# The pool branch of an encoder's mixing stage: three passes of high and low parts in place of full-precision matmuls

## The chip, the cores and the metric

The kernel runs on one core of a Trainium2 chip. The metric is the time in microseconds that the device takes for one execution; smaller is better. The engines are called TensorE (PE in the profile; its weight loads are PEld), VectorE (DVE), ScalarE (ACT), GpSimd (POOL) and SyncE (SP, which here only issues DMAs).

## The reference

The kernel computes one encoder layer for two sequences of 1024 tokens with 1024 channels, in float32. Of the layer, the mixing stage matters here: a projection of the normalized input gives q, k, v, a swish gate, a pooling input p (512 channels) and two gates; the retention branch and the pooling branch are merged, and an output projection and a gated MLP follow. The pooling branch:

```python
for gi, w in enumerate((2, 4, 8, 16)):          # four groups of 128 channels
    pg = p[..., gi * 128:(gi + 1) * 128]
    ...                                         # centred window mean over w tokens
    outs.append(mean - pg)
pooled = jnp.stack(outs, axis=2)
branch_b = jnp.einsum('bsgi,gio->bsgo', pooled, w_pool_grp).reshape(b, s, D_MODEL)
branch_b = branch_b * pool_scale
merged = sigmoid(gate_a) * branch_a + sigmoid(gate_b) * branch_b
```

Per sequence these are four products of a 1024x128 pooled input with 128x256 weights.

## The kernel before

The two sequences go one after the other through the regions mix, out, mid and ffn. The mix region runs four pairs of heads (`pr` 0 to 3), so there are eight pairs in all. A pair takes the weights of its projections in eleven blocks of 128x1024: 0 to 3 are q, k, v, 4 is the pooling input P, 5 the swish gate of head 0 (GS0), 6 gate A (GA0), 7 gate B (GB0), and 8 to 10 the same three of head 1. Each block arrives by DMA in one of two buffers `w_raw`; ScalarE copies it into a reduced-precision high part (`split`, L1383, into `w_split`), GpSimd subtracts that from the block to get the low part (`remainder`, L1813), and TensorE multiplies in three passes (high x high, high x low, low x high; `unit`, L883, six matmuls of 128x512 per step of the inner dimension). A next block into the same buffer waits for the remainder two blocks before it.

There is no planner: each engine's list of instructions is written out by hand, and semaphores (the tallies such as `kd_done`) order them between engines. Within a pair, TensorE's list is: unit P, unit GS0, the turns of q and k, `products(0)` (L1282, keys times values for the states), `scores`, unit GA0, `outputs(0)` (L1306 and L1307), unit GB0 with `products(1)` put in at its step 2, `outputs(1)`, `branch_b(0)`, unit GS1 with the turn of the normed output of head 0 (L1118) at its step 2, unit GA1, the turn of head 1, unit GB1, `branch_b(1)`. Units wait only for their own parts of the weights and for a free PSUM slot; `products(h)` waits for `kd_done`, `outputs(h)` for the scores (`pt_done`) and the states, the turn for `retn_done`.

VectorE's list around the change is, for head 1: `decayed_k` (two instructions, kdp, L2393, written once outputs(0) has left kdp free), `decayed_q` (two, L2401), `states` (14, L2420), `scores` (L2430); then for head 0 `statistics` of outputs(0), `aggregate` (its last result is veps, L2447), `centred` (L2453) and `normed` (L2459), which needs the power that GpSimd takes of veps (grs, L1817).

`branch_b(h)` (L1310 to L1321) is the product in question: two matmuls of 128x512 on float32 operands, the weights `wpool` (128x256, both heads) and `poolU` (the pooled input of 128x1024, made by VectorE early in the pair). The program issues two matmuls; the trace records four. It waits for `pool_step` and `wpool_in`. VectorE's `branch_b` (L2486) reads the result.

Three more places are touched. In SBUF `poolU` lies at 196.0625 KiB, `wpool` at 202.125, the decay tables `dec` at 200.125 and the keys `kT` at 180. In the third pair of the first sequence GpSimd runs `out_unit_sums` behind remainders 2, 5, 8 and 10, four sums of 128x512 each time (L1889 to L1894). In the last pair of a sequence ScalarE and GpSimd start on the weights of the next regions: `piece_high` and `piece_low` (L1462, L1857) split the first weight pieces of the MLP, `out_high` and `out_low` (L1481, L1883) those of the output projection, which TensorE takes in 28 steps (`out_product`, L970) right behind the last `branch_b`; piece 0 goes to `f_w_first`, at 180 KiB.

Of the kernel before, what the change touches and what calls it, by code (L numbers as in the profile page):

```python
# [204 lines left out]
def encoder_program(nc, x, xt, vec, conv, w_ada, w_in, decay_f, decay_b, w_pool, w_out, w_up, w_down, consts, y):  # L205
    ctx = ExitStack()
    with ctx:
# [3 lines left out]
        def sem(name):  # L211
            return ctx.enter_context(nc.semaphore(name))
# [8 lines left out]
        def at(name, kib, shape, dt=F32):  # L221
            return nc.alloc_sbuf_tensor_at(name, shape, dt, offset=FIXED + int(kib * 1024))
# [44 lines left out]
        dec = at("dec", 200.125, [P, 4, P])  # L267
        wpool = at("wpool", 202.125, [P, 256])


# [47 lines left out]
        def tally(name, setup=0, **per):  # L318
            return Tally(sem(name), setup, **per)
# [33 lines left out]
        table_args = sem("table_args")  # L353
        sil_tanh = sem("sil_tanh")

# [56 lines left out]
        cent_done = tally("gn_centred", 0, mix=2)  # L412
        retn_done = tally("gn_done", 0, mix=2)
        th_done = tally("tanh_swish", 0, mix=2)
        sw_done = tally("swish_done", 0, mix=2)
# [456 lines left out]
        def _(pe):  # L872
# [368 lines left out]
            for seq in range(N_SEQ):  # L1241
                merged, merged_t, rot, v_sb, tokb, kdp, qdT, qT = mix_buffers[seq]
                pre = ("swap", 0, 0) if seq else first
                for pr in range(PAIRS):
# [65 lines left out]
                    def branch_b(h):  # L1310
                        slot = slot_of(where, f"BB{h}")
                        if h == 0:
                            pe.wait_ge(*cent_done.at(where, 1))
                        else:
                            pe.wait_ge(*sw_done.at(where, 2))
                        pe.wait_ge(*pool_step.at(where, 8))
                        pe.wait_ge(*wpool_in.at(where, 16))
                        for b in range(2):
                            ins = pe.matmul(ps[:, slot, b * HALF:(b + 1) * HALF], wpool[:, h * P:(h + 1) * P],  # L1319
                                            poolU[:, b * HALF:(b + 1) * HALF], start=True, stop=True)  # L1320
                        ins.then_inc(full[slot].sem, 1)  # L1321
# [57 lines left out]
        def _(act):  # L1379
# [203 lines left out]
            act.wait_ge(vec_in, 16)  # L1583
            act.activation(sil_raw[:, :], vecT[:, R_C:R_C + 2 * KC], ACT.Tanh, scale=0.5).then_inc(sil_tanh, 1)
            for t in range(4):
# [33 lines left out]
            for seq in range(N_SEQ):  # L1619
# [11 lines left out]
                for pr in range(PAIRS):  # L1631
# [26 lines left out]
                    split(where, 8)  # L1658
                    tanh_half(where, "GA0", bufB, ta_done)
                    act.wait_ge(*filled(where, "GA0"))  # L1660
                    split(where, 9)
                    act.wait_ge(*ga_done.at(where, 1))
                    tanh_half(where, "GB0", bufB, tb_done)
                    act.wait_ge(*filled(where, "GB0"))
                    split(where, 10)
# [7 lines left out]
                    if pr == PAIRS - 1:  # L1673
                        act.wait_ge(*filled(where, "SC1"))
                        piece_high(("ffn", seq, 0), 0)
                        act.wait_ge(*filled(where, "O1"))
                        piece_high(("ffn", seq, 0), 1)
                        out_high(out, 0)
                        out_high(out, 1)
# [15 lines left out]
                act.wait_ge(*filled(("mix", seq, PAIRS - 1), "BB1"))  # L1695
                for q in range(2, 4):
                    piece_high(where, q)
# [110 lines left out]
        def _(pool):  # L1808
# [110 lines left out]
            for seq in range(N_SEQ):  # L1919
# [8 lines left out]
                for pr in range(PAIRS):  # L1928
                    where = ("mix", seq, pr)
                    for i in range(3 if seq and pr == 0 else 2, N_MIX):  # L1930
                        remainder(where, i)
                        if i in (9, 10):
                            h = i - 9
                            pool.wait_ge(*veps_done.at(where, h + 1))
                            inverse_root(grs[:, :], veps[:, :]).then_inc(grs_done.sem, 1)
                        if seq == 0 and pr == 2 and i in (2, 5, 8, 10):
                            out_unit_sums((2, 5, 8, 10).index(i))
                    if pr < PAIRS - 1:
                        for i in range(2):
                            remainder(("mix", seq, pr + 1), i)  # L1940
                mid, out = ("mid", seq, 0), ("out", seq, 0)
                where = ("ffn", seq, 0)
                for q in range(2):
                    piece_low(where, q)
                for m in range(5):
                    out_low(out, m)
                for q in range(2, 4):
                    piece_low(where, q)
# [37 lines left out]
        def _(dve):  # L1986
# [215 lines left out]
            dve.wait_ge(const_in, 16)  # L2202
            dve.wait_ge(sil_tanh, 1)
            dve.scalar_tensor_tensor(sil_raw[:, :], sil_raw[:, :], 1.0, vecT[:, R_C:R_C + 2 * KC], ALU.add,
# [84 lines left out]
            step(dve.scalar_tensor_tensor(small[:, 0, :], logit, -1.0, logit, ALU.mult, ALU.max))  # L2289
            dve.wait_ge(table_act, 1)  # L2290
            step(dve.tensor_scalar(small[:, 2, :], small[:, 1, :], 2.0, None, ALU.add))
# [25 lines left out]

            dve.wait_ge(table_act, 2)
            dve.tensor_scalar(pairT[:, :, T_DK:T_DK + 4], pairT[:, :, T_DK:T_DK + 4], K_SCALE, None, ALU.mult)
# [421 lines left out]
```

## Time and profile before

| what | value |
|---|---|
| median of 3 timed runs | 2669.09 us (2669.01 to 2669.43) |
| profiled execution | 2670.42 us, span 2668.6 us |
| granted TensorE clock over the span | 0.993 |
| TensorE busy | 2617.0 us, 98% of the span |
| VectorE, ScalarE, GpSimd busy | 59%, 37%, 47% |
| matmuls of the pool branch, L1319 | 64 records, 593 ns each on average |

The page comes from one execution; its span runs from the first to the last instruction, and the execution's own time holds some 2 us around it. Matmuls are pipelined and overlap in the records, so the distance from start to start tells what one costs, not its recorded length. In the rows, a time in brackets is idle time of the engine just before the instruction, with what ended it. Rows of a timeline merge neighbouring instructions of one line (x2 is two of them).

### The profile page before, as it was taken

The numbers are of one execution on the slowest core, as the hardware profiler recorded it, in microseconds if no ns is written. First come the engines' busy times: TensorE is split into PE (matmuls) and PEld (weight loads), VectorE is DVE, ScalarE is ACT, GpSimd is POOL, SyncE is SP. The second block draws the span as 40 slices with busy tenths as digits, with TensorE's granted clock in tenths as the row PEclk, the third lists the DMA queues.
The fourth block names the chain that finished last, engine by engine and source line by source line (L and its number), as shares of the span: only waits on it lengthen the run. The fifth ranks groups of instructions, "written<-read, shape, count | busy, mean of one in ns | idle before, by whom it ended". The sixth has DMA issues, their size and how long they took to land.

```text
span 2668.6 us, 32272 instructions
## 1 busy us (share of the span) xinstructions
PE 2617.0 (98%) x12220; PEld 2135.3 (80%) x12220; DVE 1582.7 (59%) x2055; ACT 986.7 (37%) x1430; POOL 1262.9 (47%) x844
## 2 busy tenths in 40 slices
PE   7999999999999999999999999999999999999998
PEld 4787888888777888878878888888877788888886
DVE  3663657376787666675848373645768655546434
ACT  5111111114554555555621111111246554544443
POOL 1221143226367777745652212122453877775645
PEclk9999999999999999999999999999999999999998
DMA  8415133314225444487641212121240333234764
GB/s 327 151 37 199 48 124 103 93 34 148 75 81 177 166 150 154 166 318 254 188 135 39 81 32 75 42 85 48 80 146 24 111 114 108 87 108 165 220 195 147
DMA packets 296345, 335.76 MB, mean 126 GB/s; under 512 B 15872, under 2 KB 189312, under 8 KB 294144
## 3 DMA queue, kind: packets, MB, share of 16 engines
q1 hardware_dynamic: 293312, 323.22, 37.4%
q10 hardware_dynamic: 2880, 10.49, 1.1%
q8 instruction: 98, 1.61, 0.3%
q14 instruction: 55, 0.45, 0.1%
HBM read 258.15 MB, written 75.50 MB: 125 GB/s over the span
## 4 chain that ended last, share of the span: by engine, by line
PE 88%; DVE 5%; ACT 2%; issue 1%; DMA 1%; POOL 1%; SPq 0%; POOLq 0%; DVEq 0%; ACTq 0%
PE ps L914 25%; PE ps L883 23%; PE ps L1075 14%; PE ps L1252 13%; PE ps L970 5%; PE ps L1307 1%; PE ps L1282 1%; PE ps L1306 1%; PE ps L1118 1%; PE ps L1319 1%; PE ps L1007 1%; ACT h_full L1504 1%; DVE sq L2060 1%; POOL y_sq L1832 1%; PE ps L1293 1%
## 5 line engine op out<-in xcount | busy, mean ns | idle before, releaser
L1857 POOL TENSOR_TENSOR f_w<-f_ring,f_w 128x512 fp32r<-128x512 f32 x434 | 597.7, 1383 | 399.4 <-ACT f_w L1462 394.1
L914 PE MATMUL ps<-hc_hi,f_w 128*128 128x512 f32 x2240 | 691.9, 390 | 6.6 <-ACT u_act L1538 3.9
L1813 POOL TENSOR_TENSOR w_split<-w_raw,w_split 128x1024 fp32r<-128x1024 f32 x88 | 223.7, 2545 | 678.0 <-ACT w_split L1383 677.9
L883 PE MATMUL ps<-h_hi,w_split 128*128 128x512 f32 x1792 | 500.8, 395 | 0.0
L914 PEld LDWEIGHTS ps<-hc_hi,f_w 128*128 128x128 f32 x2240 | 420.6, 188 | 97.1 <-ACT u_act L1538 5.2
L914 PE MATMUL ps<-hc_lo,f_w 128*128 128x512 f32 x1120 | 436.4, 390 | 0.0
L1075 PE MATMUL ps<-act_ring,f_w 128*128 128x512 f32 x1848 | 421.3, 390 | 2.5 <-DVE act_ring L2174 2.5
L1075 PEld LDWEIGHTS ps<-act_ring,f_w 128*128 128x128 f32 x1848 | 346.7, 188 | 76.0 <-issue 3.9
L883 PEld LDWEIGHTS ps<-h_hi,w_split 128*128 128x128 f32 x1792 | 332.1, 188 | 83.7 <-issue 17.2
L1462 ACT ACTIVATE f_w<-f_ring 128x512 fp32r<-128x512 f32 x434 | 269.7, 623 | 250.3 <-POOL f_ring L1867 110.0
L1252 PE MATMUL ps<-w_split,h_hi 128*128 128x512 f32 x1024 | 322.3, 396 | 4.9 <-DVE h_lo L2047 4.9
L883 PE MATMUL ps<-h_lo,w_split 128*128 128x512 f32 x896 | 276.5, 390 | 0.0
L2174 DVE TENSOR_TENSOR act_ring<-f_ring,act_ring 128x512 fp32r<-128x512 f32 x154 | 145.0, 947 | 175.9 <-ACT act_ring L1516 175.5
L914 PEld LDWEIGHTS ps<-hc_lo,f_w 128*128 128x128 f32 x1120 | 210.7, 188 | 43.9
L1252 PEld LDWEIGHTS ps<-w_split,h_hi 128*128 128x128 f32 x1024 | 192.6, 189 | 51.8 <-issue 9.7
L1252 PE MATMUL ps<-w_split,h_lo 128*128 128x512 f32 x512 | 200.4, 391 | 0.0
L883 PEld LDWEIGHTS ps<-h_lo,w_split 128*128 128x128 f32 x896 | 168.2, 188 | 35.8
L1393 ACT ACTIVATE bufB<-ps 128x1024 f32<-128x1024 f32 x32 | 32.8, 1024 | 367.9 <-PE ps L883 367.9
L970 PE MATMUL ps<-out_ring,f_w 128*128 128x512 f32 x672 | 159.3, 399 | 0.0
L1516 ACT ACTIVATE act_ring<-f_ring 128x512 fp32r<-128x512 f32 x154 | 97.1, 630 | 166.1 <-PE ps L1075 151.1
L1383 ACT ACTIVATE w_split<-w_raw 128x1024 fp32r<-128x1024 f32 x88 | 92.1, 1054 | 169.6 <-PE ps L1252 129.1
L970 PEld LDWEIGHTS ps<-out_ring,f_w 128*128 128x128 f32 x672 | 129.0, 192 | 28.9 <-issue 1.9
(210 smaller groups left out, 3233.6 us busy)
## 6 DMA issues: line engine op xcount, KB each, us to landing
f_ring<-in_w_up SPq DMA_DIRECT2D x160, 256.0 KB, 3.2
f_ring<-gated_out SPq DMA_DIRECT2D x154, 256.0 KB, 3.0
w_raw<-in_w_in SPq DMA_DIRECT2D x56, 512.0 KB, 4.1
gated_out<-gated_up SPq DMA_DIRECT2D x44, 512.0 KB, 4.0
f_ring<-down_sums SPq DMA_DIRECT2D x88, 256.0 KB, 3.0
gated_out<-t_gated SPq DMA_DIRECT2D x22, 768.0 KB, 6.3
f_ring<-in_w_down SPq DMA_DIRECT2D x66, 256.0 KB, 3.3
ada_late<-in_w_ada SPq DMA_DIRECT2D x16, 1024.0 KB, 5.4
```

The source lines that it names most:

```text
L883: ins = pe.matmul(ps[:, slot, b * HALF:(b + 1) * HALF], w[:, w_slot, col:col + P], a[:, k, b * HALF:(b + 1) * HALF], start=first and n == ...
L914: ins = pe.matmul(ps_row[:, half_of(bank)], a[:, cols], b, start=i in (0, 1, 3) and k == 0 and n == 0, stop=k == KQ - 1 and n == 2, skip_g ...
L970: ins = pe.matmul(ps_row[:, half_of(bank)], a[:, j * P:(j + 1) * P], b, start=i in (0, 1, 3) and c == 0 and o == 0, stop=c == PAIRS - 1 an ...
L1075: ins = pe.matmul(ps_row[:, half_of(bank)], a[:, j * P:(j + 1) * P], b, start=i in (0, 1, 3) and c == 0 and p == 0, stop=c == CHUNK_PAIRS ...
L1252: ins = pe.matmul(ps[:, slot, (t % 2) * HALF:(t % 2 + 1) * HALF], a[:, k, t * P:(t + 1) * P], w[:, ws, col:col + HALF], start=k == 0 and n ...
L1383: act.activation(w_hi[:, BLOCKS[where[0]][i][1], :], w_raw[:, i % 2, :], ACT.Copy).then_inc(hi_done.sem, 1)
L1393: act.activation(dst[:, :], ps[:, slot, :], ACT.Tanh, scale=0.5).then_inc(t.sem, 1)
L1462: act.activation(piece_slot(q)[:, 0, :], piece_raw(q), ACT.Copy).then_inc(piece_hi.sem, 1)
L1516: act.activation(act_of(where[1], m)[0], ring_slot(UP_LOADS + 2 * m + 1), ACT.Copy).then_inc(a_hi.sem, 1)
L1813: pool.tensor_tensor(w_lo[:, ws, :], w_raw[:, i % 2, :], w_hi[:, ws, :].bitcast(F32), ALU.subtract).then_inc(lo_done.sem, 1)
L1857: pool.tensor_tensor(piece_slot(q)[:, 1, :], piece_raw(q), piece_slot(q)[:, 0, :].bitcast(F32), ALU.subtract).then_inc(piece_lo.sem, 1)
L2174: dve.tensor_tensor(low, ring_slot(UP_LOADS + 2 * m + 1), high.bitcast(F32), ALU.subtract).then_inc(a_lo.sem, 1)
```

## The change

The pool branch's two operands are split into high and low parts, and the product is taken in three passes like the units. ScalarE copies `poolU` into `pool_hi` (over `kT`) and `wpool` into `wpool_hi` (over `dec`); GpSimd subtracts in place, `pool_lo` over `poolU` and `wpool_lo` over `wpool`. TensorE waits for both low parts in place of the pooled input and the weights, and issues six matmuls per head in place of two. Since `pool_hi` lies where `f_w_first` does, the first two MLP pieces move behind the last `branch_b`, on ScalarE and on GpSimd. One semaphore of the start (`sil_tanh`) is merged into another, and the counts of its waits follow.

```diff
@@ -266,6 +266,8 @@
         poolU = at("poolU", 196.0625, [P, S + 2 * PAD])
         dec = at("dec", 200.125, [P, 4, P])
         wpool = at("wpool", 202.125, [P, 256])
+        pool_hi, pool_lo = at("pool_hi", 180, [P, S], F32R), at("pool_lo", 196.0625, [P, S], F32R)
+        wpool_hi, wpool_lo = at("wpool_hi", 200.125, [P, 256], F32R), at("wpool_lo", 202.125, [P, 256], F32R)
 
 
         sq = [[at(f"sq{n}_{k}", kib, [P, S]) for k, kib in enumerate(places)]
@@ -351,7 +353,6 @@
         sil_step = sem("sil_step")
         table_act = sem("table_act")
         table_args = sem("table_args")
-        sil_tanh = sem("sil_tanh")
 
         x_in = [tally(f"x_in{i}", 0, first=16, swap=16) for i in range(TT)]
         x_squared = tally("x_squared", 0, first=TT, swap=TT)
@@ -411,6 +412,8 @@
         grs_done = tally("gn_rstd", 0, mix=2)
         cent_done = tally("gn_centred", 0, mix=2)
         retn_done = tally("gn_done", 0, mix=2)
+        branch_hi = tally("pool_branch_hi", 0, mix=2)
+        branch_lo = tally("pool_branch_lo", 0, mix=2)
         th_done = tally("tanh_swish", 0, mix=2)
         sw_done = tally("swish_done", 0, mix=2)
         ta_done = tally("tanh_a", 0, mix=2)
@@ -1313,11 +1316,11 @@
                             pe.wait_ge(*cent_done.at(where, 1))
                         else:
                             pe.wait_ge(*sw_done.at(where, 2))
-                        pe.wait_ge(*pool_step.at(where, 8))
-                        pe.wait_ge(*wpool_in.at(where, 16))
-                        for b in range(2):
-                            ins = pe.matmul(ps[:, slot, b * HALF:(b + 1) * HALF], wpool[:, h * P:(h + 1) * P],
-                                            poolU[:, b * HALF:(b + 1) * HALF], start=True, stop=True)
+                        pe.wait_ge(*branch_lo.at(where, 2))
+                        for n, (w, a) in enumerate(((wpool_hi, pool_hi), (wpool_lo, pool_hi), (wpool_hi, pool_lo))):
+                            for b in range(2):
+                                ins = pe.matmul(ps[:, slot, half_of(b)], w[:, h * P:(h + 1) * P], a[:, half_of(b)],
+                                                start=n == 0, stop=n == 2)
                         ins.then_inc(full[slot].sem, 1)
 
                     def turn_ret(h):
@@ -1581,7 +1584,7 @@
             for t in range(TT // 2):
                 load_x(0, t)
             act.wait_ge(vec_in, 16)
-            act.activation(sil_raw[:, :], vecT[:, R_C:R_C + 2 * KC], ACT.Tanh, scale=0.5).then_inc(sil_tanh, 1)
+            act.activation(sil_raw[:, :], vecT[:, R_C:R_C + 2 * KC], ACT.Tanh, scale=0.5).then_inc(table_act, 1)
             for t in range(4):
                 square_x(first, t)
             split(("mix", 0, 0), 0)
@@ -1657,10 +1660,16 @@
                     act.wait_ge(*filled(where, "GS0"))
                     split(where, 8)
                     tanh_half(where, "GA0", bufB, ta_done)
+                    act.wait_ge(*filled(where, "SC1"))
+                    act.wait_ge(*pool_step.at(where, 8))
+                    act.activation(pool_hi[:, :], poolU[:, 0:S], ACT.Copy).then_inc(branch_hi.sem, 1)
                     act.wait_ge(*filled(where, "GA0"))
                     split(where, 9)
                     act.wait_ge(*ga_done.at(where, 1))
                     tanh_half(where, "GB0", bufB, tb_done)
+                    act.wait_ge(*pt_done.at(where, 2))
+                    act.wait_ge(*wpool_in.at(where, 16))
+                    act.activation(wpool_hi[:, :], wpool[:, :], ACT.Copy).then_inc(branch_hi.sem, 1)
                     act.wait_ge(*filled(where, "GB0"))
                     split(where, 10)
                     act.wait_ge(*mg_done.at(where, 1))
@@ -1671,10 +1680,7 @@
                     tanh_half(where, "GA1", bufB, ta_done)
                     out = ("out", seq, 0)
                     if pr == PAIRS - 1:
-                        act.wait_ge(*filled(where, "SC1"))
-                        piece_high(("ffn", seq, 0), 0)
                         act.wait_ge(*filled(where, "O1"))
-                        piece_high(("ffn", seq, 0), 1)
                         out_high(out, 0)
                         out_high(out, 1)
                     act.wait_ge(*ga_done.at(where, 2))
@@ -1693,7 +1699,7 @@
                 mid = ("mid", seq, 0)
                 where = ("ffn", seq, 0)
                 act.wait_ge(*filled(("mix", seq, PAIRS - 1), "BB1"))
-                for q in range(2, 4):
+                for q in range(4):
                     piece_high(where, q)
                 for m in range(4, OUT_STEPS):
                     out_act_high(out, m)
@@ -1929,6 +1935,14 @@
                     where = ("mix", seq, pr)
                     for i in range(3 if seq and pr == 0 else 2, N_MIX):
                         remainder(where, i)
+                        if i == 8:
+                            pool.wait_ge(*branch_hi.at(where, 1))
+                            pool.tensor_tensor(pool_lo[:, :], poolU[:, 0:S], pool_hi[:, :].bitcast(F32),
+                                               ALU.subtract).then_inc(branch_lo.sem, 1)
+                        if i == 9:
+                            pool.wait_ge(*branch_hi.at(where, 2))
+                            pool.tensor_tensor(wpool_lo[:, :], wpool[:, :], wpool_hi[:, :].bitcast(F32),
+                                               ALU.subtract).then_inc(branch_lo.sem, 1)
                         if i in (9, 10):
                             h = i - 9
                             pool.wait_ge(*veps_done.at(where, h + 1))
@@ -1940,11 +1954,9 @@
                             remainder(("mix", seq, pr + 1), i)
                 mid, out = ("mid", seq, 0), ("out", seq, 0)
                 where = ("ffn", seq, 0)
-                for q in range(2):
-                    piece_low(where, q)
                 for m in range(5):
                     out_low(out, m)
-                for q in range(2, 4):
+                for q in range(4):
                     piece_low(where, q)
                 for m in range(5, OUT_STEPS):
                     out_low(out, m)
@@ -2200,7 +2212,7 @@
             first = ("first", 0, 0)
             dve.wait_ge(vec_in, 16)
             dve.wait_ge(const_in, 16)
-            dve.wait_ge(sil_tanh, 1)
+            dve.wait_ge(table_act, 1)
             dve.scalar_tensor_tensor(sil_raw[:, :], sil_raw[:, :], 1.0, vecT[:, R_C:R_C + 2 * KC], ALU.add,
                                      ALU.mult).then_inc(sil_step, 1)
             dve.wait_ge(sil_step, 2)
@@ -2287,7 +2299,7 @@
             dve.wait_ge(tables_in, 80)
             logit = lg[:, :, :, :].rearrange("p a b c -> p (a b c)")
             step(dve.scalar_tensor_tensor(small[:, 0, :], logit, -1.0, logit, ALU.mult, ALU.max))
-            dve.wait_ge(table_act, 1)
+            dve.wait_ge(table_act, 2)
             step(dve.tensor_scalar(small[:, 2, :], small[:, 1, :], 2.0, None, ALU.add))
             step(dve.reciprocal(small[:, 2, :], small[:, 2, :]))
             step(dve.tensor_tensor(small[:, 3, :], small[:, 1, :], small[:, 2, :], ALU.mult))
@@ -2315,7 +2327,7 @@
                 ins = dve.tensor_copy(pairT[:, :, col:col + 2], lg[:, d, :, :])
             ins.then_inc(table_args, 1)
 
-            dve.wait_ge(table_act, 2)
+            dve.wait_ge(table_act, 3)
             dve.tensor_scalar(pairT[:, :, T_DK:T_DK + 4], pairT[:, :, T_DK:T_DK + 4], K_SCALE, None, ALU.mult)
             for col, row, factor in ((T_GAIN, R_GAIN, 0.25), (T_PS, R_PS, 0.5)):
                 step(dve.tensor_scalar(pairT[:, :, col:col + 2], vecT[:, row:row + 8].rearrange("p (a b) -> p a b", b=2),
```

## Rows read from the trace of the kernel before

**Rows 1.** The page: busy time by engine, and the chain's shares

```profile
PE 2617.0 (98%) x12220; PEld 2135.3 (80%) x12220; DVE 1582.7 (59%) x2055; ACT 986.7 (37%) x1430; POOL 1262.9 (47%) x844
...
PE 88%; DVE 5%; ACT 2%; issue 1%; DMA 1%; POOL 1%; SPq 0%; POOLq 0%; DVEq 0%; ACTq 0%
```

**Rows 2.** Windows: stretch, its length, busy us (instructions), clock, DMA share, GB/s

```profile
500.00:600.00 100.00, 100.00 (x522) 84.38 (x521) 61.93 (x112) 15.70 (x18) 20.63 (x9) 1.00 0.15 43
```

**Rows 3.** Line L1319 (min/median/max ns), then TensorE's timeline (start, us, ...)

```profile
L1319 PE MATMUL ps<-poolU,wpool x64: 591/592/595, 151.7 to 1920.2; 128*128 128x512 f32 x64
...
151.69 1.88 PE L1319 MATMUL ps<-poolU,wpool 128*128 128x512 f32 x4
...
153.88 0.63 PE L883 MATMUL ps<-h_lo,w_split 128*128 128x512 f32 x2
```

**Rows 4.** TensorE's timeline, first pair: unit GB0, products(1), outputs(1), the turn

```profile
135.35 0.71 PE L883 MATMUL ps<-h_hi,w_split 128*128 128x512 f32 x2
135.89 0.62 PE L883 MATMUL ps<-h_lo,w_split 128*128 128x512 f32 x2
136.35 1.07 PE L883 MATMUL ps<-h_hi,w_split 128*128 128x512 f32 x4
...
138.16 1.95 PE L1282 MATMUL ps<-v_sb,kdp 128*128 128x128 f32 x16
...
148.12 0.38 PE L1306 MATMUL ps<-v_sb,kdp 128*128 128x128 f32 x2
...
156.19 1.03 PE L1118 MATMUL ps<-cst,tokb 128*128 128x128 f32 x8
```

**Rows 5.** ScalarE's timeline: first pair, and a copy of 128x512

```profile
132.98 1.05 ACT L1383 ACTIVATE w_split<-w_raw 128x1024 fp32r<-128x1024 f32 x1
148.38 1.02 ACT L1393 ACTIVATE bufB<-ps 128x1024 f32<-128x1024 f32 x1 [14.36 <-PE ps L883]
149.30 1.05 ACT L1383 ACTIVATE w_split<-w_raw 128x1024 fp32r<-128x1024 f32 x1
...
607.42 0.62 ACT L1462 ACTIVATE f_w_open<-f_raw_open 128x512 fp32r<-128x512 f32 x1
```

**Rows 6.** GpSimd's timeline, third pair: one of the four sums of 128x512

```profile
414.27 1.29 POOL L1891 TENSOR_TENSOR out_unit<-out_unit 128x512 f32<-128x512 f32 x1
```

**Rows 7.** GpSimd's timeline, first pair: remainder 9, the first power

```profile
134.10 2.47 POOL L1813 TENSOR_TENSOR w_split<-w_raw,w_split 128x1024 fp32r<-128x1024 f32 x1 [12.06 <-ACT w_split L1383]
149.35 1.64 POOL L1817 TENSOR_TENSOR grs<-veps,mhalf 128x8 f32<-128x8 f32 x1 [12.78 <-DVE veps L2447]
```

**Rows 8.** Timelines of VectorE and GpSimd, third pair: kdp of head 0

```profile
391.81 1.40 DVE L2393 TENSOR_SCALAR kdp<-rot,pairS 128x512 f32<-128x512 f32 x1
...
391.81 3.94 DVE L2393 TENSOR_SCALAR kdp<-rot,pairS 128x512 f32<-128x512 f32 x2
...
392.89 2.57 POOL L1813 TENSOR_TENSOR w_split<-w_raw,w_split 128x1024 fp32r<-128x1024 f32 x1
```

**Rows 9.** VectorE's timeline, first pair: head 1's keys to head 0's normed output

```profile
135.63 1.62 DVE L2393 TENSOR_SCALAR kdp<-rot,pairS 128x512 f32<-128x512 f32 x2 [1.29 <-PE ps L1307]
137.28 2.46 DVE L2401 TENSOR_TENSOR qdT<-qT,dec 64x1024 f32<-64x1024 f32 x2
...
145.57 1.23 DVE L2430 SCALAR_TENSOR_TENSOR kdp<-ps,dec 128x1024 f32<-128x1024 f32 x1
...
149.10 0.17 DVE L2447 TENSOR_SCALAR veps<-mv 128x8 f32<-128x8 f32 x1
...
151.02 3.36 DVE L2459 TENSOR_TENSOR tokb<-tokb,grs 128x1024 f32<-128x1024 f32 x1 [0.62 <-POOL grs L1817]
```

**Rows 10.** Timelines of TensorE and GpSimd, the first sequence's last pair and after

```profile
618.87 21.46 PE L970 MATMUL ps<-out_ring,f_w 128*128 128x512 f32 x92
...
621.88 3.98 POOL L1857 TENSOR_TENSOR f_w_open<-f_raw_open,f_w_open 128x512 fp32r<-128x512 f32 x2
```

## The prediction

> **What bounds the kernel now.** I read the page first, then a table of busy times by stretch, then the timelines of TensorE and of the three other compute engines through one head pair of the mixing stage. The page says that TensorE is busy 98% of the span and carries 88% of the chain of waits [rows 1]; a 100 us stretch inside the mixing stage shows it busy for all 100 us at full clock [rows 2]. So a matmul saved there is time saved, and an instruction that makes TensorE wait there is time lost, microsecond for microsecond. The other engines are only half busy, but they form a relay around TensorE, and what has to be read is the slack at each hand-over. All times below are those of the first pair of the first sequence; the other pairs repeat them to within 0.05 us, with one exception named below.
>
> **What the removed matmuls cost.** Each head's product poolU x wpool is four records of the matmul line, all 64 alike [rows 3]. The first of one product starts at 151.69 and the second group of the next unit at 153.88 [rows 3]; that is 2.19 us, of which one group of two matmuls of the next unit is 0.45 (four groups lie between 136.35 and 138.16 [rows 4]). The product thus costs 1.74 us.
>
> **What the new ones cost.** Six matmuls in three groups of two are exactly what one k step of a unit is: 3 x 0.453 = 1.36 us. Behind the 128-column products the first group takes 0.54 (135.35 to 135.89 [rows 4]) but follows them 0.07 sooner, which cancels to 0.02. Saving: 0.36 us per product, 0.72 per pair, 16 products, **5.8 us**. The Trainium skill (FP8 and Floating Point Precision, TensorE Precision Notes) says that true FP32 is four passes through the array; three passes for four would save a quarter, 0.43 us of 1.74, or 6.9 us in all. The rows give less, and I keep their 5.8.
>
> **What the change adds per pair.** ScalarE: a copy of 128x1024 into pool_hi, put between tanh of gate A and the split of block 9, and a copy of 128x256 into wpool_hi, put between tanh of gate B and the split of block 10. GpSimd: a subtraction of 128x1024 (pool_lo) ahead of remainder 9 and one of 128x256 (wpool_lo) behind it, ahead of the first power (grs). No row shows 128x256. Linear in the columns from the 128x512 and 128x1024 rows, the copy is about 0.41 (0.62 and 1.05 [rows 5]) and the subtraction about 0.8 (1.29 [rows 6] and 2.47 [rows 7]); each lies between nothing and its 128x512 row, and I take the linear values as the nearer. ScalarE sits idle for 14.36 us between the two places [rows 5], so its copies delay nothing by themselves. On GpSimd the same is not true, because of what it shares with VectorE.
>
> **The collision.** The third pair's decayed keys show what sharing means [rows 8]. These are two instructions of VectorE (kdp). They wait while a subtraction of GpSimd runs; when it ends, the first one runs, finishing at 393.21; the next GpSimd instruction, already in the queue, starts at 392.89 and holds the second one up until 395.75. The two engines take turns, one instruction each, and the loser waits for the whole of the winner's. Now put pool_lo in. ScalarE's copy runs at 132.98 in place of the split [rows 5], so pool_lo starts at 134.10, where remainder 9 started, and ends where that ended, at 136.57 [rows 7]. Remainder 9 is ready by then (its split now ends at 135.0) and starts at 136.53. VectorE's kdp of the second head is there from 135.63 [rows 9]. Before, both its instructions followed remainder 9 and were done at 137.25. After, the first follows pool_lo, remainder 9 (2.57 with the first's turn in it, as in [rows 8]) takes the port to 139.10, and the second ends 0.29 behind it: **139.39**.
>
> TensorE wants these keys at 138.16, for products(1) in the middle of unit GB0 [rows 4]. Queued behind that wait are the rest of GB0 and everything after. Hand-over costs 0.07 (ScalarE's end at 134.03 to GpSimd's start at 134.10), and I add 0.07, an estimate, for a weight load that is no longer hidden: products(1) starts at 139.53, a **stall of 1.37 us**.
>
> **What is late next.** decayed_q moves from 137.28 to 139.42, so the scores of the second head end at 146.80 + 2.14 = 148.94 [rows 9]; outputs(1) now starts at 148.12 + 1.37 = 149.49 [rows 4], 0.5 us of slack left. Branch B of head 0 follows 3.57 us later, at 153.06. Its new wait: tanh of gate B starts at 148.38 + 1.37 = 149.75, wpool_hi runs 0.92 behind it (the pitch of the two in [rows 5]) to 151.08, wpool_lo from 151.15 to 151.95. Slack 1.1 us, no stall. But wpool_lo stands ahead of grs: veps is ready at 149.27 + 2.14 = 151.41 [rows 9], grs starts at 151.95, VectorE's normed at 153.62 (1.67 behind, as now: 149.35 to 151.02 [rows 7, 9]), and it takes 3.36 because it collides with remainder 10, as now: 156.98. TensorE turns it at 156.19 + 1.37 - 0.36 = 157.20 [rows 4]. 0.15 us of slack after the hand-over; I charge nothing, and keep it as a rival. SyncE's loads are not touched: the buffer that remainder 9 frees is next loaded behind block 0 of the next pair, which waits for remainder 10 anyway. Sum of an ordinary pair: 1.37 - 0.72 = **+0.65 us**, seven times: +4.55.
>
> **The exception** is the third pair of the first sequence, where GpSimd runs four sums of 128x512 between remainder 8 and remainder 9 (1.29 each when free [rows 6]). They now stand behind pool_lo, and so across kdp and decayed_q, whose four VectorE instructions each get one sum in front: in the frame above kdp ends at 138.3 (stall 0.3), the two of decayed_q end at 140.6 and 142.9 in place of 138.5 and 139.74, and the scores end at 150.0 where outputs(1) wants them at 148.4. Stall 2.0 in all, less 0.72: +1.3. Bounds: 0.3 (no turn lost in decayed_q) to 4.4 (each turn costs 1.37).
>
> **The last pair of each sequence.** Two of the four early weight pieces move behind BB1, on ScalarE (2 x 0.52) and on GpSimd, where the two late ones took 3.98 [rows 10]. The copies end at about 621.8, before out_act_high(4) at 622.3. GpSimd reaches out_low(5) some 4 us later, at 629.9, done by 631.6; TensorE, at 21.46/92 x 12 = 2.8 us a step from 618.87 [rows 10], wants it at about 632.5. Nothing, with a bound of 1 us each. The merged semaphores move no work.
>
> **Sum.** 7 x 0.65 + 1.3 = +5.8 us on the profiled execution (2670.42 us, 1.8 of it outside the span). That execution is 1.33 above the median of the timed runs, 2669.09, so the median should come to **2674.9**.
>
> **Rivals.**
> *VectorE keeps the port while it has work queued (faster).* Then kdp and decayed_q end as now, nothing stalls, and only the 5.8 us of matmuls go: 2663.3. For it: TensorE has no wait in this stretch today, and decayed_q has its 2.46 us there undisturbed [rows 9]. Against it: [rows 8], the same instruction in the same collision. The point that decides is whether the second kdp ends before 138.1.
> *The turn falls one instruction later.* Both kdp pass, remainder 9 runs from 137.2, decayed_q waits for it and ends 2.15 us late; the scores come at 148.95 where TensorE wants them at 148.12: a stall of 0.9 per pair against 0.72 gained, about 1.5 us over the pairs: 2671 with the third pair.
> *The power comes late too (slower still).* If 128x256 costs what 128x512 does, grs starts 0.21 + 0.49 us later and the turned head misses its slot by 0.55 us in each pair: 8 x 0.55 = 4.4 more, 2679.3.
> That three passes don't shorten the product can hardly be; the unit's own groups have the same form.
>
> **How the numbers follow.** Forecast 0.57 (own range 2673 to 2677.5), VectorE first 0.15, turn one later 0.13, power late 0.15. A measurement of this kernel tells about 0.2%, 5.3 us, from no change, so slower means above 2674.4; some 0.2 of the forecast's 0.57 lies below that. Slower: 0.37 + 0.15 = 0.52; same: 0.2 + 0.13 = 0.33; faster: 0.15. The range leaves out the faster rival alone: 2668.5 to 2680.
>
> **What would show it.** In the profile after: TensorE waits for VectorE's kdp eight times, 1.4 us each, at products(1); the second kdp of each pair ends behind remainder 9; the new matmuls of the pool branch have means like the units' 390 ns and the next unit follows them 1.36 us after their first; no wait on wpool_lo. If TensorE shows no wait in GB0, the collision is wrong and the time is near 2663; if it waits at outputs(1) for the scores in ordinary pairs, the turn fell later; if it waits at the turn of head 0 for tokb, the power was late.

## The result and the profile after

The change makes the kernel slower: 2677.87 us (median of 7 runs, 2673.22 to 2681.04) against 2669.09 us, ratio 1.0031, 95% interval 1.0022 to 1.0041. That is a loss of 5.9 to 10.9 us where 5.8 were forecast. The measured time lies inside the forecast's range of 2668.5 to 2680, and 0.4 us above the narrower range (2673 to 2677.5) that the prediction gave its main line.

The page of the changed kernel first, busy times and the chain's shares. Its span is 2676.5 us, 7.9 more than before.

```profile
PE 2615.5 (98%) x12252; PEld 2141.4 (80%) x12252; DVE 1604.8 (60%) x2055; ACT 997.4 (37%) x1446; POOL 1291.9 (48%) x860
...
PE 88%; DVE 5%; ACT 2%; issue 2%; DMA 1%; POOL 1%; SPq 0%; POOLq 0%; DVEq 0%; ACTq 0%
```

Beside [rows 1], TensorE is 1.5 us less busy in a longer span, and the chain has one per cent more "issue". VectorE is 22 us busier with the same 2055 instructions. Most of that is time held up and not work: some 20 us of it are longer records of kdp and veps, and of decayed_q in the third pair. The table of what TensorE waited for shows where the time went. Columns: the waiting line, who released it, us in total, times, the longest.

```profile
PE ps L1285 <- issue: 8.1, 7, 1.2
...
PE ps L1309 <- DVE kdp L2442: 1.2, 1, 1.2
```

L1285 is products(h) in the new numbering (L1282 before). Seven new waits there and one at outputs (L1309), the third pair's; before, neither line had any. "issue" in the first line means that the profile found no release for it. The timelines do. VectorE, first pair, head 1's keys and what follows:

```profile
135.43 3.75 DVE L2405 TENSOR_SCALAR kdp<-rot,pairS 128x512 f32<-128x512 f32 x2 [1.29 <-PE ps L1310]
139.22 2.46 DVE L2413 TENSOR_TENSOR qdT<-qT,dec 64x1024 f32<-64x1024 f32 x2
...
147.50 1.23 DVE L2442 SCALAR_TENSOR_TENSOR kdp<-ps,dec 128x1024 f32<-128x1024 f32 x1
...
153.42 3.42 DVE L2471 TENSOR_TENSOR tokb<-tokb,grs 128x1024 f32<-128x1024 f32 x1 [1.09 <-POOL grs L1823]
```

GpSimd, the same stretch:

```profile
133.91 2.47 POOL L1940 TENSOR_TENSOR pool_lo<-poolU,pool_hi 128x1024 fp32r<-128x1024 f32 x1 [12.06 <-ACT pool_hi L1665]
136.34 2.56 POOL L1819 TENSOR_TENSOR w_split<-w_raw,w_split 128x1024 fp32r<-128x1024 f32 x1
151.02 0.77 POOL L1944 TENSOR_TENSOR wpool_lo<-wpool,wpool_hi 128x256 fp32r<-128x256 f32 x1 [12.12 <-ACT wpool_hi L1672]
151.75 1.64 POOL L1823 TENSOR_TENSOR grs<-veps,mhalf 128x8 f32<-128x8 f32 x1
```

TensorE, the same stretch:

```profile
116.74 1.95 PE L1285 MATMUL ps<-v_sb,kdp 128*128 128x128 f32 x16
...
139.29 2.02 PE L1285 MATMUL ps<-v_sb,kdp 128*128 128x128 f32 x16 [1.16 <-issue]
...
149.35 0.38 PE L1309 MATMUL ps<-v_sb,kdp 128*128 128x128 f32 x2
...
152.84 0.71 PE L1322 MATMUL ps<-pool_hi,wpool_hi 128*128 128x512 f32 x2
153.39 0.62 PE L1322 MATMUL ps<-pool_hi,wpool_lo 128*128 128x512 f32 x2
153.85 0.63 PE L1322 MATMUL ps<-pool_lo,wpool_hi 128*128 128x512 f32 x2
154.31 0.63 PE L886 MATMUL ps<-h_hi,w_split 128*128 128x512 f32 x2
154.78 0.63 PE L886 MATMUL ps<-h_lo,w_split 128*128 128x512 f32 x2
...
157.08 1.04 PE L1121 MATMUL ps<-cst,tokb 128*128 128x128 f32 x8
```

This execution runs 0.20 us ahead of the one before as it enters the stretch (products(0) at 116.74 against 116.94). With that taken off [rows 4, 7, 9]: pool_lo stands where remainder 9 stood; remainder 9 follows at 136.34 and ends at 138.90; kdp, which took 1.62, takes 3.75 and ends at 139.18, 0.28 behind remainder 9; products(1) starts at 139.29, 1.33 later than before; outputs(1) at 149.35, 1.43 later. The product of head 0 then wins 0.33: the second group of the next unit is 1.10 late (154.78 against 153.88 less 0.20 [rows 3]), the turn 1.09.

In three of the eight pairs (the fourth of the first sequence, the first and third of the second) that product wins only 0.2, because wpool_lo makes a second collision. It starts 0.02 to 0.03 us ahead of VectorE's veps there, and veps takes 0.73 us in place of 0.17; `centred` behind it ends later, and the product, which waits for `centred` too, starts 0.06 behind that and 0.12 later than in the other pairs. In those the two start within 0.01 us of each other or, in the third pair, well apart, and veps keeps its 0.17. GpSimd, VectorE and TensorE, fourth pair:

```profile
583.80 0.73 POOL L1944 TENSOR_TENSOR wpool_lo<-wpool,wpool_hi 128x256 fp32r<-128x256 f32 x1 [12.10 <-ACT wpool_hi L1672]
...
583.83 0.73 DVE L2459 TENSOR_SCALAR veps<-mv 128x8 f32<-128x8 f32 x1
584.48 1.21 DVE L2465 TENSOR_TENSOR tokb<-ps,mv 128x1024 f32<-128x1024 f32 x1
...
585.75 0.73 PE L1322 MATMUL ps<-pool_hi,wpool_hi 128*128 128x512 f32 x2
```

Over the whole mixing stage, the turn of q and k that opens the second sequence, and the last product of each sequence's four pairs, in the kernel before:

```profile
617.56 1.88 PE L1319 MATMUL ps<-poolU,wpool 128*128 128x512 f32 x4
...
1427.08 1.91 PE L1118 MATMUL ps<-cst,rot 128*128 128x128 f32 x16
...
1918.86 1.88 PE L1319 MATMUL ps<-poolU,wpool 128*128 128x512 f32 x4
```

and in the changed one:

```profile
621.67 0.64 PE L1322 MATMUL ps<-pool_hi,wpool_hi 128*128 128x512 f32 x2
...
1434.08 1.91 PE L1121 MATMUL ps<-cst,rot 128*128 128x128 f32 x16
...
1929.50 0.64 PE L1322 MATMUL ps<-pool_hi,wpool_hi 128*128 128x512 f32 x2
```

The first sequence's pairs lose 4.11 + 0.20 = 4.31 us up to there, the second's 10.64 - 7.00 = 3.64; less 0.33 for each last product itself, 7.3 us over the eight pairs. The span is 7.9 longer, so all that lies ahead of, between and behind the pairs adds up to +0.6: -0.2 ahead of the first, +3.2 between the sequences, -2.4 behind the second. Matmul by matmul, 0.27 and 0.32 us of this are lost at the same matmul in the output projection of either sequence (experiment 5 says why). Most of the rest comes in jumps of either sign, up to 3.2 us, where the granted clock falls for a few us in one trace and not, or for less, in the other. Two places show it that have the same waits of TensorE in both kernels; each row holds one place. In the kernel before (columns as in [rows 2]):

```profile
1370.00:1390.00 20.00, 18.57 (x84) 14.80 (x83) 13.79 (x17) 1.41 (x2) 7.89 (x6) 1.00 0.48 185
...
1990.00:2010.00 20.00, 16.01 (x56) 11.75 (x55) 11.51 (x16) 6.38 (x11) 6.07 (x5) 0.83 0.20 59
```

and in the changed one, where the same waits come some 5 and 11 us later:

```profile
1380.00:1400.00 20.00, 18.57 (x77) 14.75 (x76) 9.57 (x18) 1.66 (x2) 6.14 (x4) 0.91 0.52 189
...
2000.00:2020.00 20.00, 16.01 (x68) 11.29 (x67) 14.64 (x20) 9.55 (x17) 6.71 (x5) 1.00 0.21 63
```

TensorE waits 1.4 us in the first row of each kernel, and 2.3 and 1.7 us in the second; its clock behind these waits was not the same. A single pair of traces is therefore good to 2 or 3 us as a whole, and to some hundredths inside a stretch at full clock, such as the pairs.

### The profile page after: what moved, and what is told of

It is laid out like the page before. It is cut to its first block, busy times and chain, and to the rows that moved or that the text cites. A ratio compares the mean times of both kernels' runs of the same rounds, so it can differ in the third digit from the quotient of the medians.

```text
span 2676.5 us, 32382 instructions
## 1 busy us (share of the span) xinstructions
PE 2615.5 (98%) x12252; PEld 2141.4 (80%) x12252; DVE 1604.8 (60%) x2055; ACT 997.4 (37%) x1446; POOL 1291.9 (48%) x860
## 4 chain that ended last, share of the span: by engine, by line
PE 88%; DVE 5%; ACT 2%; issue 2%; DMA 1%; POOL 1%; SPq 0%; POOLq 0%; DVEq 0%; ACTq 0%
PE ps L917 25%; PE ps L886 22%; PE ps L1078 14%; PE ps L1255 13%; PE ps L973 5%; PE ps L1309 1%; PE ps L1310 1%; PE ps L1285 1%; PE ps L1121 1%; PE ps L1010 1%; PE ps L1322 1%; ACT h_full L1507 1%; DVE sq L2072 1%; POOL y_sq L1838 1%; PE ps L1296 1%
```

## The experiments

Four kernels ran on one chip and a fifth on another. Their ratios are to the kernel before, 2668.85 us on the first chip and 2668.69 on the second.

**1. The high part made earlier.** Only ScalarE's list changes; pool_lo follows, since GpSimd has nothing else to do there.

```diff
+                    act.wait_ge(*filled(where, "SC1"))
+                    act.wait_ge(*pool_step.at(where, 8))
+                    act.activation(pool_hi[:, :], poolU[:, 0:S], ACT.Copy).then_inc(branch_hi.sem, 1)
                     tanh_half(where, "GA0", bufB, ta_done)
-                    act.wait_ge(*filled(where, "SC1"))
-                    act.wait_ge(*pool_step.at(where, 8))
-                    act.activation(pool_hi[:, :], poolU[:, 0:S], ACT.Copy).then_inc(branch_hi.sem, 1)
```

> The changed kernel with one step moved: ScalarE copies pool_hi ahead of tanh of gate A (it waits for the scores' matmuls and the pooled input only), so that GpSimd's pool_lo runs some 12 us earlier, behind remainder 8 and while VectorE updates the states, and remainder 9 has its old place. Nothing is left out. Theory (turns between pool_lo, remainder 9 and VectorE's kdp make TensorE wait 1.4 us at products(1) in each pair): the eight waits go, remainder 9 and kdp stand as in the kernel before, only the shorter products are left: 2669.1 - 16 x 0.33 = about 2664, ratio 0.998, with no TensorE wait in unit GB0. Rival A (the moved MLP pieces in the output projection cost the time): ratio stays above 1.0015. Rival B (the three passes save nothing and the relay costs): no better than 1.000.

Measured: 2663.32 us, ratio 0.9978 (0.9969 to 0.9987). GpSimd and VectorE in the first pair:

```profile
121.72 3.30 POOL L1940 TENSOR_TENSOR pool_lo<-poolU,pool_hi 128x1024 fp32r<-128x1024 f32 x1
133.73 2.47 POOL L1819 TENSOR_TENSOR w_split<-w_raw,w_split 128x1024 fp32r<-128x1024 f32 x1 [8.71 <-ACT w_split L1386]
```

```profile
118.23 4.53 DVE L2413 TENSOR_TENSOR qdT<-qT,dec 64x1024 f32<-64x1024 f32 x2
...
135.26 1.62 DVE L2405 TENSOR_SCALAR kdp<-rot,pairS 128x512 f32<-128x512 f32 x2 [1.29 <-PE ps L1310]
```

and TensorE:

```profile
137.34 0.62 PE L886 MATMUL ps<-h_hi,w_split 128*128 128x512 f32 x2
137.79 0.94 PE L1285 MATMUL ps<-v_sb,kdp 128*128 128x128 f32 x7
```

kdp is back at 1.62 us, products(1) follows its unit at the normal pitch of 0.45, and TensorE's table of waits has no line for products or outputs at all. pool_lo takes 3.30 here because one turn of decayed_q falls into it, and that costs nobody anything: its own 4.53 is the 4.52 that the changed kernel and the one before have there. The theory holds, both rivals fail, and this version is faster than both kernels: by 5.5 us than the one before, with 3.5 to 8.3 as its interval.

**2. Remainder 9 yields.** pool_lo stays in its collision; remainder 9 waits until VectorE is through.

```diff
+                        if i == 9:
+                            pool.wait_ge(*qdT_done.at(where, 2))
                         remainder(where, i)
```

> The changed kernel with one wait added: GpSimd starts remainder 9 only when VectorE has finished decayed_q of the second head. pool_lo stays where the change put it, in collision with the first kdp as remainder 9 was before. Nothing is left out. Theory (it is remainder 9, taking its turn between the two kdp, that makes them late): seven of eight waits at products(1) go, kdp ends at about the old time; the third pair keeps its loss of about 1.7, since the four sums of 128x512 still follow pool_lo directly: 2664 + 1.7 = about 2665.5, ratio 0.9987. Rival (pool_lo itself, or the copies on ScalarE, delay kdp): the waits stay and the ratio is 1.003.

Measured: 2665.78 us, ratio 0.999 (0.9982 to 0.9999). GpSimd, VectorE and TensorE (the third pair's outputs(1)):

```profile
133.46 2.47 POOL L1942 TENSOR_TENSOR pool_lo<-poolU,pool_hi 128x1024 fp32r<-128x1024 f32 x1 [12.06 <-ACT pool_hi L1665]
139.18 2.40 POOL L1819 TENSOR_TENSOR w_split<-w_raw,w_split 128x1024 fp32r<-128x1024 f32 x1 [3.25 <-DVE qdT L2415]
```

```profile
134.98 1.63 DVE L2407 TENSOR_SCALAR kdp<-rot,pairS 128x512 f32<-128x512 f32 x2 [1.29 <-PE ps L1310]
...
139.62 5.28 DVE L2434 SCALAR_TENSOR_TENSOR state<-state,pairS,ps 64x128 f32<-64x128 f32 x14
```

```profile
438.11 0.49 PE L1309 MATMUL ps<-v_sb,kdp 128*128 128x128 f32 x2 [1.23 <-DVE kdp L2444]
```

With pool_lo in the same place as in the changed kernel and only the second instruction of GpSimd taken away, kdp takes 1.63 us and the seven waits are gone. So it is not pool_lo, not the copies, and not the amount of GpSimd work that hurts: it is the second GpSimd instruction in the queue, taking its turn between the two of VectorE. The third pair keeps its loss, because there the sums and not remainder 9 are the second instruction. The rows show the limit of this too: remainder 9 now runs beside VectorE's 14 state updates, which read one tensor from PSUM, and neither is held up (5.28 us as in the kernel before, and 2.40).

**3. The passes alone.**

```diff
-                        for b in range(2):
-                            ins = pe.matmul(ps[:, slot, b * HALF:(b + 1) * HALF], wpool[:, h * P:(h + 1) * P],
-                                            poolU[:, b * HALF:(b + 1) * HALF], start=True, stop=True)
+                        for n in range(3):
+                            for b in range(2):
+                                ins = pe.matmul(ps[:, slot, half_of(b)], h_hi[seq][:, 1, h * P:(h + 1) * P],
+                                                h_hi[seq][:, 0, half_of(b)], start=n == 0, stop=n == 2)
```

> The kernel before, with the pool branch's two matmuls per head replaced by the six of three passes, on parts of the normalized input that are in SBUF anyway: no copies, no subtractions, no moved pieces, the old waits. The pool branch's product is not computed. Theory: this is the change's gain alone, 16 x 0.33 = 5.3 us: about 2664, ratio 0.998. Rival (three passes take as long as the full-precision records): ratio 1.000.

Measured: 2662.54 us, ratio 0.9976 (0.9966 to 0.9985): the gain is real and amounts to 6.3 us, with 4.0 to 9.1 as its interval. The trace has 0.80 per pair, 6.4 in all. In the trace the product of head 1 takes 1.36 us from its first matmul to the next unit:

```profile
187.70 1.52 PE L1320 MATMUL ps<-h_hi 128*128 128x512 f32 x6
189.06 0.62 PE L1252 MATMUL ps<-w_split,h_hi 128*128 128x512 f32 x2
```

**4. The split alone.** The changed kernel with the product taken in full precision from the high parts.

```diff
-                        for n, (w, a) in enumerate(((wpool_hi, pool_hi), (wpool_lo, pool_hi), (wpool_hi, pool_lo))):
-                            for b in range(2):
-                                ins = pe.matmul(ps[:, slot, half_of(b)], w[:, h * P:(h + 1) * P], a[:, half_of(b)],
-                                                start=n == 0, stop=n == 2)
+                        for b in range(2):
+                            ins = pe.matmul(ps[:, slot, half_of(b)], wpool_hi[:, h * P:(h + 1) * P].bitcast(F32),
+                                            pool_hi[:, half_of(b)].bitcast(F32), start=True, stop=True)
```

> The changed kernel with its copies, subtractions, waits and moved pieces, but the product taken by two full-precision matmuls per head, on the high parts alone (the low parts are left out of the product). Theory: the change's loss alone: 2669.1 + 7 x 1.4 + 1.7 + about 0.5 = about 2681, ratio 1.0045, with the eight waits at products(1) or outputs(1) unchanged. Rival (the loss comes from the new matmuls, for instance their extra weight loads, not from the relay): ratio near 1.000.

Measured: 2682.4 us, ratio 1.0052 (1.0039 to 1.0064). TensorE's waits:

```profile
PE ps L1285 <- issue: 8.1, 7, 1.2
...
PE ps L1309 <- DVE kdp L2441: 1.2, 1, 1.2
...
PE ps L973 <- DVE xT L2204: 0.6, 2, 0.3
```

The eight waits are the changed kernel's to the tenth (the last line belongs to experiment 5). In this trace wpool_lo starts first and veps takes 0.72 to 0.75 us in all seven ordinary pairs, each of which loses 0.13 us more by it. The loss alone is 13.6 us (2682.4 - 2668.85), the gain alone 6.3, and 13.6 - 6.3 = 7.3 against the 8.8 of the whole, within the intervals: as far as the times can tell, the two halves of the change add up.

**5. The moved pieces alone.** The kernel before with the change's edits to `piece_high` and `piece_low` and nothing else.

```diff
-                        act.wait_ge(*filled(where, "SC1"))
-                        piece_high(("ffn", seq, 0), 0)
                         act.wait_ge(*filled(where, "O1"))
-                        piece_high(("ffn", seq, 0), 1)
...
-                for q in range(2, 4):
+                for q in range(4):
                     piece_high(where, q)
...
-                for q in range(2):
-                    piece_low(where, q)
                 for m in range(5):
                     out_low(out, m)
-                for q in range(2, 4):
+                for q in range(4):
                     piece_low(where, q)
```

> The kernel before with nothing but the first two MLP weight pieces moved behind the last product of the pool branch, on ScalarE and on GpSimd, as the change moves them. Nothing is left out. Theory (the prediction's: GpSimd reaches out_low(5) some 4 us later, but still 0.5 to 1 us ahead of TensorE): no change, ratio 1.000, and no TensorE wait in the first 60 us of the output projection. Rival (the steps of the output projection come late): 1 to 2 us longer per sequence, ratio 1.0005 to 1.0015, with a TensorE wait for out_low or out_act_low.

Measured: 2669.37 against 2668.69 us, ratio 1.0003 (0.9994 to 1.0012). GpSimd, and the one new wait of TensorE:

```profile
624.05 5.15 POOL L1854 TENSOR_TENSOR f_w_open<-f_raw_open,f_w_open 128x512 fp32r<-128x512 f32 x3
629.16 10.25 POOL L1880 TENSOR_TENSOR f_w<-f_ring,f_w 128x512 fp32r<-128x512 f32 x6
```

```profile
PE ps L970 <- DVE xT L2188: 0.6, 2, 0.3
```

The first out_low behind the pieces starts at 629.16 and ends some 1.7 us later, ahead of the step that wants it at 632.8. TensorE never waits for out_low or out_act_low; it waits twice for 0.3 us on `update_x`, which VectorE reaches later because it takes turns with GpSimd for longer (its operations on 128x512 take 1.77 us each beside the queue of out_low, 0.68 without). Matmul by matmul, some 0.75 us per sequence are lost at that place. The times alone (1.6 us faster to 3.2 slower) can't tell the forecast from the rival; the trace shows a small loss, of another cause than either named. The changed kernel's table has no such wait, but it loses 0.27 and 0.32 us at the same matmul; experiment 4, with the same lists of VectorE and GpSimd, has the wait in full.

## Why the prediction was right, point by point

*Where the time goes.* The step "remainder 9 takes the port between the two kdp" was the one that decided the sign, and it came out as worked: kdp forecast to end at 139.39, seen at 139.18 + 0.20 = 139.38; products(1) at 139.53, seen at 139.49. It rested on one collision of the same instruction elsewhere [rows 8]. (What kdp waits for first there is not a subtraction, as the prediction has it, but the last of the four sums, L1894, which ends at 392.93; the turns are the same.) Experiment 2 shows the cause, and experiment 1 that with it gone every pair gains. The Trainium skill (SBUF — State Buffer, Who interferes with whom) describes such a rule: VectorE and GpSimd share one pair of ports, as a lock held for a whole instruction, and a VectorE instruction takes part if it has two inputs in SBUF or runs in a two-port mode. The traces agree, with 1.62 against 3.75 us for kdp, and with 5.28 us for the state updates, one of whose two tensors is in PSUM, alone and beside remainder 9. That the lock changes hands after each instruction when both engines have more queued is what the rows add.

*The number* agrees less well than the mechanism. The measured 2677.87 is 3.0 above the forecast of 2674.9 and lies nearer to the 2679.3 of the rival in which the power comes late. By the time alone that rival would have been the better one; the trace excludes it, since the turn of head 0 waits in no pair. The pairs lose 7.3 us in the trace where 5.8 were forecast: some 0.5 by a smaller gain, 0.4 by a longer stall, 0.4 by a second collision and 0.4 by a wait that is not the change's, less 0.1 in the third pair. The output projections lose 0.6 where nothing was charged. That the timed runs say 8.8 is within what they can resolve (5.9 to 10.9).

*The gain* was mis-sized: 0.72 us per pair forecast, 0.65 to 0.68 seen where nothing else interferes, some 0.5 us over the eight pairs. (In experiment 1, over the second and third pair of the second sequence, the turn of q and k goes from 1566.79 - 1565.34 = 1.45 us ahead of the kernel before to 1846.20 - 1843.39 = 2.81.) The reading of 1.36 us per product holds in experiment 3; the changed kernel's six matmuls take 1.39 in head 1 (188.79 to 190.18). The quarter that the prediction worked out from the Trainium skill (FP8 and Floating Point Precision, TensorE Precision Notes), 6.9 us, was the worse estimate for the changed kernel; experiment 3's interval can't tell the two apart.

*The stall* of 1.37 us came as 1.33 at products(1) and 1.42 at outputs(1): the matmuls behind the wait ran at 0.46 in place of 0.45 us a group for a while. The 0.07 charged for a weight load stood on no row; the load and the hand-over, 0.14 in all, were seen as 0.11 (139.18 to 139.29). Net of the gain, an ordinary pair loses 0.77 us in four cases and 0.85 to 0.93 in the three with the second collision; 0.65 was forecast. Of the eight waits at products(1) that the prediction names as a sign, seven came there and the third pair's at outputs(1).

*The third pair.* kdp there forecast at 2.67 us, seen 2.67; the loss at outputs(1) forecast as 2.0, seen as 1.72 (441.57 in the changed kernel, 438.08 before, with 427.35 - 425.58 = 1.77 of lateness brought along); 1.2 net against 1.3. VectorE and TensorE:

```profile
427.35 2.67 DVE L2405 TENSOR_SCALAR kdp<-rot,pairS 128x512 f32<-128x512 f32 x2 [1.29 <-PE ps L1310]
...
441.57 0.49 PE L1309 MATMUL ps<-v_sb,kdp 128*128 128x128 f32 x2 [1.23 <-DVE kdp L2442]
```

*The waits that were ruled out.* The product never waits for wpool_lo, and the turn of head 0 does not wait for tokb: normed ends at 156.84 and the turn starts at 157.08, a slack of 0.24 where 0.15 plus the hand-over was forecast. The 128x256 forms cost 0.41 and 0.72 to 0.77 us; the linear estimates were 0.41 and 0.8. The rivals fall with that: VectorE does not keep the port (2663.3 was experiment 1's result, not the change's), the turn did not fall one instruction later, and the power was not late.

*What was missed.* The collision of wpool_lo with veps: the prediction placed wpool_lo ahead of the power only and charged nothing to VectorE, and in three pairs it costs 0.12 us each. In the output projections the prediction looked at GpSimd and TensorE but not at VectorE, which takes turns with GpSimd there for longer: 0.6 us. A third item is not the change's. The products with the adaLN weights, in units P and GS0 of the first two pairs, wait for their DMA for 1.0 us in all, 0.2 before, and 0.43 us of the net stands there; but that wait is 0.5 and 0.7 in experiments 3 and 5, which add no copy or subtraction, and absent in experiment 4, which has them all.

## What to carry to other kernels

When VectorE and GpSimd both work from SBUF, count instructions and not microseconds: back to back in its queue, a GpSimd instruction got a turn between the two kdp (and in the third pair a sum one in front of the second kdp and of each decayed_q). So a second one placed next to a first delays VectorE's second instruction by most of its own length (2.13 of 2.56 us here), even when each engine is half idle. Not every VectorE instruction is held up, as the state updates of experiment 2 show. Look in the trace before for the same instruction in the same collision; it gives the price. Do this for the small instructions as well: a subtraction of 0.73 us that started 0.02 us earlier than a VectorE instruction of 0.17 us made that one take 0.73. And an added step that is needed late is best put into the earliest hole where its inputs are there: the same change, with one copy moved ahead by one tanh, turned 8.8 us of loss into 5.5 us of gain.

## What the runs showed of the hardware that was not expected

Six matmuls of the same form took 1.36 us on operands at rest and 1.39 on the pool branch's own, and the next unit's first groups ran at 0.465 in place of 0.453 us; the runs do not show why. The granted clock's falls behind the same short waits came in one execution and stayed away in another (0.83 and 1.00 in the rows above, and the other way round 1.00 and 0.91). The runs of one kernel differ by 6 to 8 us, and the clock goes with it: of the 26 executions of the kernel before on the first chip, the five with a mean granted clock of 0.993 took 2670.2 us on average and the seven with 0.995 or more 2666.6. What decides whether it falls was not tested.
